# Gathered rows beside the latent steps of a two-layer transformer step: another placing of the U units, the gate and the first V units

**Trace summary.** One profiled execution on the slowest core, in us unless ns is written; L12 is line 12 of the kernel. 1 busy time (PEld: TensorE's weight loads), 2 busy tenths in 40 slices (PEclk: granted clock), 3 DMA queues, 4 the chain that ended last, 5 costly groups with the idle time before them and its releaser, 6 DMA issues.

```text
span 2918.3 us, 22174 instructions
## 1 busy us (share of the span) xinstructions
PE 1504.6 (52%) x6664; PEld 656.9 (23%) x6664; DVE 1567.2 (54%) x4148; ACT 244.6 (8%) x555; POOL 1679.6 (58%) x1540
## 2 busy tenths in 40 slices
PE   4768655694332655553236695578420243432356
PEld 1426332262000321131001253137000000000011
DVE  0226785277887355456730477456788544444601
ACT  1211021010000011000000013101000000000000
POOL 0000654654777566566866555546577777677764
PEclk7879767796665777777567797779655555665668
DMA  6553996988999999999989797889698999999997
GB/s 258 220 227 145 363 381 237 346 316 318 335 363 410 413 413 411 403 381 388 333 337 409 276 414 276 318 291 372 250 336 306 359 369 367 369 367 393 347 356 283
DMA packets 241478, 981.84 MB, mean 336 GB/s; under 512 B 26744, under 2 KB 29176, under 8 KB 231376
## 3 DMA queue, kind: packets, MB, share of 16 engines
q0 software_dynamic: 221184, 805.40, 73.2%
q1 hardware_dynamic: 20176, 175.02, 14.8%
HBM read 977.08 MB, written 3.24 MB: 336 GB/s over the span
## 4 chain that ended last, share of the span: by engine, by line
PE 22%; DVE 22%; issue 20%; DMA 18%; POOL 13%; another core or an unknown queue 2%; ACT 1%; POOLq 0%; SPq 0%; DVEq 0%; ACTq 0%
PE acc L955 10%; DMA rows<-peer_u_in,idx 7%; POOL rows L658 6%; POOL work L658 6%; DVE rows L1637 5%; DMA rows<-peer_v_in,vidx 5%; DMA work<-peer_v_in,vidx 4%; PE psum L915 3%; PE psum L904 3%; DVE work L1252 2%; POOL wring L658 2%; DVE work L1249 2%; PE psum L719 1%; DVE work L1257 1%
## 5 line engine op out<-in xcount | busy, mean ns | idle before, releaser
L658 POOL DMA_INDIRECT rows<-peer_u_in,idx x496 | 558.6, 1126 | 606.1 <-DVE idx L1337 293.8
L1637 DVE CUSTOM_DVE_ANT_0 rows<-rows,hn 128x1024 f32<-128x1024 f32 x496 | 594.3, 1224 | 303.0 <-DMA rows<-peer_u_in,idx 272.6
L658 POOL DMA_INDIRECT rows<-peer_v_in,vidx x454 | 489.0, 1077 | 322.8 <-PE acc L955 171.8
L955 PE MATMUL acc<-rows,vw 128*32 128x512 f32 x1664 | 391.7, 904 | 476.0 <-DMA rows<-peer_v_in,vidx 304.3
L955 PE MATMUL acc<-work,vw 128*32 128x512 f32 x736 | 192.6, 850 | 336.7 <-DMA rows<-peer_v_in,vidx 158.9
L658 POOL DMA_INDIRECT work<-peer_v_in,vidx x242 | 259.6, 1073 | 157.6 <-issue 65.8
L1637 DVE CUSTOM_DVE_ANT_0 work<-work,hn 128x1024 f32<-128x1024 f32 x208 | 250.9, 1225 | 178.8 <-DMA work<-peer_u_in,idx 135.4
L658 POOL DMA_INDIRECT work<-peer_u_in,idx x208 | 235.7, 1133 | 85.4 <-issue 63.7
L955 PEld LDWEIGHTS acc<-rows,vw 128*32 128x32 f32 x1664 | 77.5, 143 | 716.2 <-issue 673.8
L719 PE MATMUL psum<-wring,work 128*128 128x512 f32 (+1 forms) x464 | 182.0, 549 | 21.4 <-DMA wring<-w_in_in 18.5
L915 PE MATMUL psum<-work,wring 128*128 128x256 f32 (+1 forms) x960 | 172.0, 343 | 5.8 <-issue 3.0
(11 more groups left out here) (214 smaller groups left out, 1728.9 us busy)
## 6 DMA issues: line engine op xcount, KB each, us to landing
wring<-mod_w_in SPq DMA_DIRECT2D x21, 2048.0 KB
wring<-w_in_in SPq DMA_DIRECT2D x18, 2048.0 KB
wring<-peer_wq_in SPq DMA_DIRECT2D x15, 2048.0 KB
wring<-w_out_in SPq DMA_DIRECT2D x7, 2048.0 KB
rows<-peer_u_in,idx POOLq DMA_INDIRECT x496
rows<-peer_v_in,vidx POOLq DMA_INDIRECT x454
work<-mod_w_in SPq DMA_DIRECT2D x3, 2048.0 KB, 7.2
wring<-w_in_in SPq DMA_DIRECT2D x4, 1056.0 KB
```

The source lines that it names most:

```text
L658: nc.gpsimd.indirect_dma_start(slots[slot_of[n]], None, table, bass.IndirectOffsetOnAxis(ap=at[:, col + r:col + r + 1], axis=0))\
L955: ins = mm(acc[half][QUAD * j:QUAD * (j + 1), :], w[:, at:at + QUAD], four[j][0][:, half * CHUNK:(half + 1) * CHUNK], start=(r == 0), stop ...
L1637: V.tensor_tensor_reduce(held, held, hn[n][:, :], 1.0, 0.0, ALU.mult, ALU.add, dots[:, dots_at(k, t) + r:dots_at(k, t) + r + 1]).then_inc( ...
```

**Old kernel.**

- median of 3 runs: 2923.61 us (2908.74 to 2927.32)
- profiled execution: 2920.1 us, span 2918.3 us
- TensorE busy: 1504.6 us (52%)
- VectorE busy: 1567.2 us (54%)
- GpSimd busy: 1679.6 us (58%)
- ScalarE busy: 244.6 us (8%)
- mean DMA rate: 336 GB/s, 981.84 MB
- mean granted TensorE clock: 0.711

**Computes.**

```python
xbc = jax.nn.silu(depthwise_conv_centred(xbc, conv_w, conv_b))     # "convolution"
dt = jax.nn.softplus(dt_raw + dt_bias)
a_cs = jnp.cumsum(dtc * a, axis=2)                                 # "cumulated decays"
...
def block(args):                                                   # per 128 tokens
    xb, ib, gb = args
    act = jnp.einsum("td,thkd->thk", xb, u_tab[ib])                # U rows: 128 gathers of 128 x 1024
    return jnp.einsum("thk,thkd->td", jax.nn.gelu(act) * gb, v_tab[ib])   # V rows: the same again
```

**Modification.** A stage's units run at its end. `"dt"` lies behind the convolution, `"conv"` behind the cumulated decays, `("decay", t)` and `("seg", t)` within chunk t of the scan, `("head", i)` within attention head i. After the change no unit runs at `"dt"`, the four units of `"conv"` follow the decays, U15 runs at `("seg", 0)`, GELU and weights run one stage later each, and V0 runs at the first head. The number of rows, slots and instructions of each kind stays.

```diff
 BESIDE_LATENT = {
-    ("in", 2): "u0 u1 u2", ("in", 3): "u3 u4 u5", ("in", 4): "u6 u7 u8 u9", "dt": "u10 u11", "conv": "u12 u13",
-    ("decay", 0): "u14 u15", ("seg", 0): "g0", ("decay", 1): "w0 s0 s1", ("seg", 1): "v0 v1",
-    ("head", 0): "v2", ("head", 1): "v3 v4", ("head", 2): "v5 u16", ("head", 3): "s2 v6", ("head", 4): "v7 u17",
+    ("in", 2): "u0 u1 u2", ("in", 3): "u3 u4 u5", ("in", 4): "u6 u7 u8", "conv": "u9 u10 u11 u12",
+    ("decay", 0): "u13 u14", ("seg", 0): "u15", ("decay", 1): "g0", ("seg", 1): "w0 s0 s1",
+    ("head", 0): "v0 v1", ("head", 1): "v2 v3", ("head", 2): "v4 u16", ("head", 3): "s2 v5 v6", ("head", 4): "v7 u17",
     ("head", 5): "v8 v9 s3", ("head", 6): "v10 u18", ("head", 7): "v11 v12", "wo": "v13 v14 v15 u19",
...
 def beside_latent(st, early):
 
-    texts = dict(BESIDE_LATENT) if early else BESIDE_LATENT | BESIDE_OPENING | {"dt": "u11"}
+    texts = dict(BESIDE_LATENT) if early else BESIDE_LATENT | BESIDE_OPENING | {"conv": "u11 u12"}
```

**Estimate beforehand.** VectorE was taken to bound the latent steps between convolution and scan, the ten-slot ring and gather issue the heads. Two steps at 1.5 us lasting delay summed to +3 us; forecast 2927 us, range 2908 to 2944 us.

**Outcome.** About level: a run takes 0.35% more time than it did.

| | before | after |
|---|---|---|
| median of 42 runs each | 2922.08 us | 2932.96 us |
| profiled execution, span | 2918.3 us | 2941.2 us |
| TensorE busy, mean granted clock | 1504.6 us, 0.711 | 1537.3 us, 0.699 |
| VectorE busy | 1567.2 us | 1565.2 us |
| GpSimd busy | 1679.6 us | 1676.8 us |

The ratio is 1.0035, 95% interval 1.0018 to 1.0051: the change costs 0.35%, about 10 us (5 to 15). Instructions and bytes are the same in number, and VectorE and GpSimd are not busy for longer, so on these engines what grew is waiting. TensorE's busy time grew by 32.7 us for the same 6664 matmuls.

What follows compares the result with a forecast made beforehand.

Steps and rivals of the forecast that it cites:

- no difference that counts: Whole kernel: 2927 us, chances 0.89 for within 1%, 0.05 for faster and 0.06 for slower by over 1%.
- a ring freed later: Heads: later V matmuls free the row slots later, so the gathers behind them start later; V matmuls 8.4 us later.
- Freeing TensorE early is worth little: Behind the convolution: TensorE's 10.49 us wait goes, but the eight U rows must be reduced anyway; 0 us.
- The second decay is reached at 434 us, 0 us: First latent step, scan: VectorE reaches the second decay with the same sixteen units behind it, so 0 us.
- The wait for the second decay stays: VectorE, scan: the wait that held the 4.64 us of weights before remains after they move behind the normalisation.
- The first head up to 2.6 us later, V0 8.4 us later: After normalisation: 4.64 us of weights meet 2.04 us of waiting; first V matmuls move from 446.15 to about 454.6 us.
- 4.9 us given back by U16 one unit sooner, 3.5 us left at the third head, 1 to 2 us of it lasting: Heads: four rows less at 1.2 us each offset the 8.4 us; later waits absorb part of the rest.
- The strongest way to a slower end: Both latent steps: V's 8.4 us lasts, ring idle time is never recovered, weight-load collisions double it; 2 x 16.8 us, 2957 us.

**Why the prediction was right or wrong.**

The main cause of the measured outcome is the stop of the row gathers on a full ring of ten slots. GELU and weights one stage on, and V from the first head, put the first V matmuls 9.7 and 8.7 us later behind VectorE's copy for the second decay (11.8 to 21.5 us in the first latent step, 12.4 to 21.1 us in the second). V matmuls are the only thing that frees slots then. GpSimd's idle time ahead of the restart grew from 15.93 to 20.85 us and from 16.68 to 21.42 us, behind a further stop of 3.60 and 6.17 us that the kernel before did not have, and the DMA rate over the 90 us behind the convolution fell from 301 to 273 GB/s and from 289 to 264 GB/s. With only this part of the change the kernel took 1.0042 times the time of before (1.0009 to 1.0074); with only the U units moved, 1.0012 (0.9981 to 1.0044); with the weights and the first V units another stage later, 1.0107 (1.0059 to 1.0155); and with the late V0 kept but two U units put where the ring stood full, 0.9962 (0.9940 to 0.9985). Part or all of that last gain may come from taking their work out of the heads.

How much a stop costs can be estimated from the bytes that it puts off. In the changed kernel these are 28 and 25 GB/s over 90 us, and where its DMA runs full it moves 412 GB/s (645 to 705 us), so making them up takes (28 + 25) x 90 / 412 = 12 us; about 10 us were measured. The same estimate gives 13 us with only GELU, weights and V units moved (measured 12), 1 us with only the U units moved (4, within noise), 29 us with weights and V one stage later still (31) and 9 us with the changed kernel's U9 put back ahead of the convolution (11). It gives a gain of 5 us with the two U units in the wait (measured 11), so by it the ring accounts for about half of that gain. With GELU and weights put back into the wait and V0 left at the first head it gives 10 us where 24 us were measured (1.0082): in that kernel the stop can't be the whole cause, and the rest stays open.

- **Direction and size.** The prediction was "no difference that counts", 2927 us, with a small loss of 3 us. Measured were 2932.96 us and a loss of about 10 us (0.35%): the sign was right and the time lay inside the range, and the mechanism forecast, a ring freed later, was the right one. But the loss was about three times what was forecast. That the time lay inside the range says little, since the range of 36 us was wide against an effect of 10 us.
- **Freeing TensorE early is worth little.** Right. TensorE's wait behind the convolution fell from 10.49 to 0.61 us, and with the U units alone moved the time stayed within noise. VectorE has the rows to reduce wherever they stand.
- **"The second decay is reached at 434 us, 0 us".** In the second latent step, where no unit crosses the convolution, it held: the copy for the second decay stands 36.9 us behind the convolution before and after. In the first it failed: 434.39 us became 438.42 us. For the copy to stay at 434 us, one unit less ahead of the convolution would have had to bring the convolution's end forward by the time of four rows (4 x 1.15 us), but it ended at 390.8 us instead of 392.0 us. A difference already shows ahead of every placing that was changed: in the changed kernel the twelfth row's product started at 326.03 us, after an idle time of 8.89 us for its transfer, and at 318.67 us before. With U9 put back ahead of the convolution the same row came at 326.4 us and the copy at 437.4 us. Six traces of kernels with moved U units have that row at 322 to 326 us, the two without at 317 and 319 us; whether that is chance, or how a change behind it could cause it, stays open.
- **The wait for the second decay stays.** Right in the second step: from the copy to the decay it was 8.5 us before and 8.4 us after. In the first it grew, from 7.2 us (434.39 to 441.63 us) to 8.8 us (438.42 to 447.22 us), and the windows show a lower granted TensorE clock in it (the third number from the end). Before:

```profile
434.40:441.50 7.10, 6.11 (x28) 4.41 (x28) 4.77 (x20) 3.59 (x10) 0.00 (x0) 0.74 0.54 209
```

After:

```profile
438.00:441.00 3.00, 1.84 (x2) 0.84 (x3) 1.11 (x3) 1.54 (x2) 2.39 (x3) 0.50 0.74 205
441.00:447.00 6.00, 5.83 (x27) 4.57 (x25) 0.00 (x0) 2.17 (x8) 0.78 (x1) 0.64 0.65 238
```

It was 0.74 before, and 0.50 (the 1.2 GHz level) and then 0.64 after. TensorE had been idle for 8.23 us ahead of this work, where it was 3.67 us before, but that does not explain the clock: in the second step the idle time grew just so, from 3.67 to 8.22 us, and the clock stayed (0.63 and 0.64); and with the U units alone moved the first step has 8.48 us of idle time, a clock of 0.73 and a wait of 7.3 us. Why the first step of this one trace has the low clock is open.
- **The first head up to 2.6 us later, V0 8.4 us later.** The weights' 4.64 us did run into the attention: the first row maximum follows them without a wait. The sizes in the second latent step were right, V0 at 58.0 us behind the convolution instead of 49.3 us, 8.7 us later. In the first step the copy's 4.0 us and the wait's 1.6 us came on top: the first row maximum came 8.05 us later (452.33 to 460.38 us), V0 13.77 us later.
- **4.9 us given back by U16 one unit sooner, 3.5 us left at the third head, 1 to 2 us of it lasting.** This is the step that failed in size: by the ratio about 5 us a step lasted. At the third head the first row of U16 was reduced at 484.65 us, 7.8 us later than before's 476.89 us. In the second step it was even with before (81.5 against 81.6 us), yet the output projection began 5.7 us later behind the convolution (180.6 against 174.9 us). Judging by U16 alone missed that the V units behind it come out of the same stopped stream: the gathers restarted 8.5 us late there, and every V row in the heads with them. In the first step the projection came 14.9 us later behind the convolution (13.7 us in absolute time). Part of these delays was taken back elsewhere, since 0.35% is less than their sum. The first step's 13.7 us are not the stop alone: with only GELU, weights and V units moved the projection there came 0.3 us later, with only the U units moved 5.2 us later. Neither trace accounts for the rest.
- **The strongest way to a slower end, "2957 us", all 8.4 us of V kept in both steps and doubled.** Too strong for this change: about 10 us were measured, and not 33.6 us. That the ring's idle time costs was right; of the doubling by collisions with weight loads no run shows anything. It took V one stage later again to reach 2953.66 us (before 2920.81 us on that chip).

**What to carry to other kernels.**

In an in-order stream of gathers into a ring, the consumer whose turn it is sets the pace of the memory, however idle or busy its own engine is. Before moving a step that produces the weights of that consumer, read the gather engine's idle time: if it already ends on that consumer (15.9 and 16.7 us here), a delay of the consumer is added to it, as one stage more of delay made it 10 us longer in each step. Compare kernels by the bytes moved over a stretch that holds the stops of both, and not by the same microseconds, since a stop that has only shifted looks like a loss. If the weights must be late, put ahead of them in the stream rows that something else can use up: two U units in an 8 us wait of VectorE turned a loss of 0.35% into a gain of 0.38%, though some of it may come from the place that they left.

**What the runs showed of the hardware.**

GpSimd's gathers can take twice as long beside a run of row products on VectorE. In the changed kernel, while VectorE reduces U15's four rows without a break (433.84 to 438.4 us), and just after:

```profile
437.32 1.98 POOL L658 DMA_INDIRECT rows<-peer_v_in,vidx  x1 [0.30 <-issue]
439.61 0.93 POOL L658 DMA_INDIRECT rows<-peer_v_in,vidx  x1 [0.30 <-issue]
```

The first takes 1.98 us and the next, with VectorE done, 0.93 us. Some 140 to 170 of the 1536 gathers of each kernel take over 1.7 us. In the kernel before, 111 of its 150 have a row product beside them for over 70% of their time, but so have 296 faster ones. Where VectorE's products come 1.28 us apart instead of 1.15 us, as between 335 and 344 us of the kernel before, gathers fit between them at 0.96 to 0.99 us each. The Trainium skill, "SBUF — State Buffer", section "SBUF: two separate sides", says that VectorE and GpSimd share a pair of ports as an exclusive lock, held for the whole instruction, which a VectorE operation with two inputs in SBUF takes against a GpSimd one that reads SBUF. The gather of 1.98 us agrees with it: the product reads the row and the token vector from SBUF, and the added 1.04 us is about one product. The gathers between 335 and 344 us do not agree with a lock over the whole length that the trace shows: one starts at 335.31 us and takes 0.96 us, and a product starts beside it at 335.52 us. That the ports are the cause of the slow gathers is not shown here. It does not explain the result of this change, since the kernels before and after have 150 and 156 such slow gathers.
